# Where the parameter loads, their transposes and the router weights stand in a convolution, expert and attention kernel

## The diff under test

The first twelve weight tiles are issued ahead of the 33 parameter loads, not two. The parameter transposes go from ahead of x's to behind the first block of the input projection, and VectorE's three copies of them go behind its second block, with semaphores of their own. ScalarE builds the 42 `diag` matrices in four portions behind blocks 1 to 4, where it had five portions behind blocks 0 to 4. `rw` and `rbias` get addresses behind `diag`, which no other buffer uses while they are needed, and their four loads are issued at the start for layer 0 and after barrier 3 for layer 1.

```diff
--- before.py
+++ after.py
@@ -226,15 +226,15 @@
             return got
 
         prmA, prmB, prmC = scoped([("prmA", [P, P], F32), ("prmB", [P, P], F32), ("prmC", [P, P], F32)])
-        uT, pa, pb, ya, gb, tc, diag = scoped([
+        uT, pa, pb, ya, gb, tc, diag, rw, rbias = scoped([
             ("uT", [P, 20, T], F32), ("pa", [P, 4, CONV_A - 1 + T], F32), ("pb", [P, 4, CONV_B - 1 + T], F32),
-            ("ya", [P, 4, T], F32), ("gb", [P, 4, T], F32), ("tc", [P, 4, T], F32), ("diag", [P, len(PE_TAPS), P], F32)])
-        (xT, xe, hs, sil, aT, ye, pick, share, back, rw, rbias, lg, rs, Mt, Wt, slot, ovf_w, ovf_h, ovf_a, ovf_wt, yrow) = scoped([
+            ("ya", [P, 4, T], F32), ("gb", [P, 4, T], F32), ("tc", [P, 4, T], F32), ("diag", [P, len(PE_TAPS), P], F32),
+            ("rw", [P, KT, NR], F32), ("rbias", [P, NR], F32)])
+        (xT, xe, hs, sil, aT, ye, pick, share, back, lg, rs, Mt, Wt, slot, ovf_w, ovf_h, ovf_a, ovf_wt, yrow) = scoped([
             ("xT", [P, KT, T], F32),
             ("xe", [P, KT, QUAD, CAP], F32), ("hs", [P, DE], F32), ("sil", [P, 4, CAP], F32),
             ("aT", [P, 4, CAP], F32), ("ye", [P, TW], F32),
             ("pick", [P, NH2, QUAD, CAP], F32), ("share", [P, NH2, QUAD * CAP], F32), ("back", [P, 2, T], F32),
-            ("rw", [P, KT, NR], F32), ("rbias", [P, NR], F32),
             ("lg", [P, NH2, NR], F32), ("rs", [P, NH2, 64], F32), ("Mt", [P, NH2, NE], F32), ("Wt", [P, NH2, NE], F32),
             ("slot", [P, NH2, NE + QUAD], F32),
             ("ovf_w", [P, DE], F32), ("ovf_h", [P, 2 * DE], F32), ("ovf_a", [P, 4, P], F32), ("ovf_wt", [P, NH2, NE], F32), ("yrow", [P, NH2, D], F32)])
@@ -271,6 +271,7 @@
         lo_ready = sem("lo_ready")
         w_used = sem("w_used")
         params = sem("params")
+        prm_turned, prm_read = sem("prm_turned"), sem("prm_read")
         consts = sem("consts")
         ln_loaded = sem("ln_loaded")
         ln_used = sem("ln_used")
@@ -434,7 +435,7 @@
         STAGES = (pe_stage, act_stage, dve_stage)
         PARAM_LOADS = 6 * DEPTH + 5 + 1 + 4 + 1 + len(LN_COLUMNS)
         OVF_HALF, OVF_LOADS = 2 * KT + 8, 2 * (2 * KT + 8)
-        ROUTER_FROM, POS_FROM, MEM_FROM, FINAL_FROM = (2, 6), 9, (2, 14), len(before) + len(middle) + 2 * n_moe + len(after) - 2 * FF // TW * KG
+        ROUTER_DONE, POS_FROM, MEM_FROM, FINAL_FROM = 3, 9, (2, 14), len(before) + len(middle) + 2 * n_moe + len(after) - 2 * FF // TW * KG
 
         block = ctx.enter_context(nc.Block())
 
@@ -464,7 +465,7 @@
                 room(n)
                 sp.dma_start(tile_view(raw, slots[n], dense_of[n]), src).then_inc(raw_loaded[slots[n]], 16)
 
-            for n in range(2):
+            for n in range(RAW):
                 load(n, before[n])
             sp.wait_ge(consts, 1)
             for l in range(DEPTH):
@@ -485,7 +486,7 @@
             param(subn[:, :, :], a["diff_sub_norm_2"].partition_broadcast(P))
             assert count[0] == 16 * PARAM_LOADS
 
-            for n in range(2, len(before)):
+            for n in range(RAW, len(before)):
                 load(n, before[n])
             for layer, rest in ((0, middle), (1, after)):
                 n0 = moe_start[layer]
@@ -572,6 +573,13 @@
             lane = Lane(pool, pool_link)
             for layer in range(DEPTH):
                 norm_params(2 * layer, ("ln_mix_g", "ln_mix_b"), layer)
+                if layer == 1:
+                    for s in STAGES:
+                        pool.wait_ge(s, ROUTER_DONE)
+                pool.dma_start(rw[:, :, 0:NG], a["router_group_w"][layer].rearrange("(k p) n -> p k n", p=P)).then_inc(router_loaded, 16)
+                pool.dma_start(rw[:, :, NG:NR], a["router_expert_w"][layer].rearrange("(k p) n -> p k n", p=P)).then_inc(router_loaded, 16)
+                pool.dma_start(rbias[:, 0:NG], a["router_group_b"][layer].partition_broadcast(P)).then_inc(router_loaded, 16)
+                pool.dma_start(rbias[:, NG:NR], a["router_expert_b"][layer].partition_broadcast(P)).then_inc(router_loaded, 16)
                 if layer == 0:
 
                     pool.wait_ge(dve_stage, 1)
@@ -602,13 +610,6 @@
                         lane.link(pool.tensor_tensor(ya[:, :, :], ya[:, :, :], uT[:, 4 * j:4 * j + 4, :], ALU.add))
                     pool.tensor_tensor(ya[:, :, :], ya[:, :, :], uT[:, 0:4, :], ALU.mult).then_inc(side_conv, 1)
 
-                pool.wait_ge(dve_stage, ROUTER_FROM[layer])
-                pool.wait_ge(act_stage, ROUTER_FROM[layer])
-                pool.wait_ge(pe_stage, ROUTER_FROM[layer])
-                pool.dma_start(rw[:, :, 0:NG], a["router_group_w"][layer].rearrange("(k p) n -> p k n", p=P)).then_inc(router_loaded, 16)
-                pool.dma_start(rw[:, :, NG:NR], a["router_expert_w"][layer].rearrange("(k p) n -> p k n", p=P)).then_inc(router_loaded, 16)
-                pool.dma_start(rbias[:, 0:NG], a["router_group_b"][layer].partition_broadcast(P)).then_inc(router_loaded, 16)
-                pool.dma_start(rbias[:, NG:NR], a["router_expert_b"][layer].partition_broadcast(P)).then_inc(router_loaded, 16)
                 norm_params(2 * layer + 1, ("ln_ffn_g", "ln_ffn_b"), layer)
             pool.wait_ge(ln_used, 4)
             pool.wait_ge(dve_stage, POS_FROM)
@@ -713,19 +714,20 @@
 
 
             pe.wait_ge(consts, 4)
-            pe.wait_ge(params, 16 * PARAM_LOADS)
             pe.wait_ge(h_ready, 16)
-            pe.transpose(PS[:, 7, 0:P], prmA[:, :], ident[:, :])
-            pe.transpose(PS[:, 7, 2 * P:3 * P], prmC[:, :], ident[:, :])
-            pe.transpose(PS[:, 7, P:2 * P], prmB[:, :], ident[:, :]).then_inc(turned, 1)
             turn(x, wait=False)
             me.barrier()
 
 
             for nb in range(E_IN // TW):
                 cols_pair(TW)
+                if nb == 0:
+                    pe.wait_ge(params, 16 * PARAM_LOADS)
+                    pe.transpose(PS[:, 7, 0:P], prmA[:, :], ident[:, :])
+                    pe.transpose(PS[:, 7, 2 * P:3 * P], prmC[:, :], ident[:, :])
+                    pe.transpose(PS[:, 7, P:2 * P], prmB[:, :], ident[:, :]).then_inc(prm_turned, 1)
             me.wait(conv_in)
-            me.wait(diag_ready, E_IN // TW)
+            me.wait(diag_ready, E_IN // TW - 1)
             for i, (blk, j) in enumerate(PE_TAPS):
                 first = i == 0 or PE_TAPS[i - 1][0] != blk
                 stop = i + 1 == len(PE_TAPS) or PE_TAPS[i + 1][0] != blk
@@ -1144,7 +1146,6 @@
 
 
             me.pump(CNV - 1)
-            me.wait(turned)
             split_banks(KT)
             me.barrier()
 
@@ -1159,11 +1160,14 @@
                 last.then_inc(gemm_free[g % 2], 1)
                 if j == 1:
                     act.drain().then_inc(gate_sig, 1)
-                n_diag = len(PE_TAPS)
-                for i in range(j * n_diag // len(IN_ORDER), (j + 1) * n_diag // len(IN_ORDER)):
+                n_diag, j0 = len(PE_TAPS), max(j - 1, 0)
+                if j == 1:
+                    me.wait(prm_read)
+                for i in range(j0 * n_diag // 4, j * n_diag // 4):
                     c = 4 * PE_TAPS[i][1] + PE_TAPS[i][0]
                     last = f(diag[:, i, :], ident[:, :], ACT.Copy, scale=colB[:, c:c + 1])
-                last.then_inc(diag_ready, 1)
+                if j > 0:
+                    last.then_inc(diag_ready, 1)
             act.drain().then_inc(mix_copied, 1)
             me.pump(me.d + CNV - 1)
             me.wait(taps_done)
@@ -1516,11 +1520,7 @@
 
 
             me.pump(CNV - 1)
-            me.wait(turned)
             tt_copy = dve.tensor_copy
-            tt_copy(colA[:, :], PS[:, 7, 0:P])
-            tt_copy(colB[:, :], PS[:, 7, P:P + 4 * CONV_B])
-            tt_copy(colC[:, :], PS[:, 7, 2 * P:2 * P + LN_COLS])
             split_banks(KT)
             me.barrier()
 
@@ -1529,6 +1529,11 @@
             dve.memset(pb[:, :, 0:CONV_B - 1], 0.0)
             me.gemm_pair(KG, False)
             me.gemm_pair(KG, False)
+            me.wait(prm_turned)
+            tt_copy(colA[:, :], PS[:, 7, 0:P])
+            tt_copy(colB[:, :], PS[:, 7, P:P + 4 * CONV_B])
+            tt_copy(colC[:, :], PS[:, 7, 2 * P:2 * P + LN_COLS])
+            dve.drain().then_inc(prm_read, 1)
             me.wait(gate_sig)
             me.link(tt(pb[:, :, CONV_B - 1:], uT[:, 12:16, :], gb[:, :, :], ALU.mult))
             dve.drain().then_inc(conv_in, 1)
```

## The program it belongs to

```python
def conv_mixers(x, w_in, conv_a, conv_b_w, conv_b_bias, norm_b_g, norm_b_b, w_out):   # x: 256 x 1024
    u = x @ w_in                                          # 1024 x 2560
    a_b, a_c, a_v, b_val, b_gate = split(u)               # 512 columns each
    y_a = a_b * causal_depthwise_conv(a_c * a_v, conv_a)  # 3 taps
    g = b_val * sigmoid(b_gate)
    g = causal_depthwise_conv(g, conv_b_w) + conv_b_bias  # 31 taps
    y_b = silu(layer_norm(g, norm_b_g, norm_b_b))
    return concatenate([y_a, y_b]) @ w_out

for layer in range(2):
    mix = conv_mixers(...) if layer == 0 else stick_breaking_attention(...)
    x = layer_norm(ALPHA * x + mix, ln_mix_g[layer], ln_mix_b[layer])
    g_logits = x @ router_group_w[layer] + router_group_b[layer]      # 4 groups
    e_logits = x @ router_expert_w[layer] + router_expert_b[layer]    # 32 experts
    x = layer_norm(ALPHA * x + experts(x, g_logits, e_logits), ln_ffn_g[layer], ln_ffn_b[layer])
```

## The kernel as it stood

| what | value |
|---|---|
| median of 3 runs | 2437.04 us (2434.18 to 2437.45) |
| the profiled execution's own time | 2440.23 us |
| its span | 2438.5 us |
| TensorE busy | 2028.8 us (83%) |
| VectorE busy | 895.3 us (37%) |
| ScalarE busy | 730.4 us (30%) |
| GpSimd busy | 81.2 us (3%) |
| mean DMA rate | 236 GB/s (575.34 MB) |

### Its profile

The page is one execution under the profiler, slowest core; times in us unless marked ns, Lnnn a source line. Parts: engine busy times, 40 slices in busy tenths (PEclk is TensorE's granted clock), DMA queues, the critical chain, the costliest instruction groups (busy, mean ns, idle before and its releaser), DMA issues.

```text
span 2438.5 us, 30693 instructions
## 1 busy us (share of the span) xinstructions
PE 2028.8 (83%) x11899; PEld 1486.3 (61%) x11899; DVE 895.3 (37%) x1859; ACT 730.4 (30%) x1194; POOL 81.2 (3%) x100
## 2 busy tenths in 40 slices
PE   5878988888787779888888387997899979978997
PEld 5754544444385554444444287785888868768896
DVE  3942111111164441111111455653534546635443
ACT  4321101001134311001010244543534445435452
POOL 1900000000000000000000000000000000000000
PEclk9978999999988879999999697988999979899998
DMA  7156999999951259999999362332454533324551
GB/s 256 44 210 247 422 422 422 422 422 422 413 197 38 91 196 423 422 422 422 422 422 422 136 185 74 100 129 89 146 173 158 135 124 96 104 78 141 165 185 45
DMA packets 147037, 575.34 MB, mean 236 GB/s; under 512 B 12626, under 2 KB 24860, under 8 KB 97788
## 3 DMA queue, kind: packets, MB, share of 16 engines
q1 hardware_dynamic: 144732, 566.75, 60.9%
q0 software_dynamic: 2208, 7.28, 1.0%
HBM read 572.93 MB, written 1.05 MB: 235 GB/s over the span
## 4 chain that ended last, share of the span: by engine, by line
PE 61%; DMA 18%; DVE 8%; ACT 5%; SPq 5%; issue 2%; DVEq 0%; ACTq 0%; POOL 0%; PEldq 0%; PEld 0%; POOLq 0%
PE PS L634 57%; DMA raw_more<-in_expert_w_up_dram 11%; DMA raw<-in_expert_w_up_dram 7%; SPq L502 4%; PE PS L711 2%; DVE gb L1544 1%; DVE w_lo L1426 1%; ACT L1106 1%; ACT sp L1106 1%; ACT PS L1106 1%; PE PS L1032 1%; PE PS L968 0%; ACT w_hi L1101 0%; DMA rbias<-in_router_expert_b_dram 0%; SPq L447 0%
## 5 line engine op out<-in xcount | busy, mean ns | idle before, releaser
L1426 DVE TENSOR_TENSOR w_lo<-raw,w_hi 128x1024 fp32r<-128x1024 f32 (+3 forms) x324 | 379.6, 1179 | 391.2 <-ACT w_hi L1101 388.9
L1101 ACT ACTIVATE w_hi<-raw 128x1024 fp32r<-128x1024 f32 (+3 forms) x324 | 326.1, 1015 | 366.1 <-PE PS L634 342.9
L634 PE MATMUL PS<-ah,w_hi 128*128 128x256 f32 x1216 | 351.2, 289 | 8.5 <-DVEq L403 6.4
L634 PE MATMUL PS<-al,w_hi 128*128 128x256 f32 x1216 | 348.7, 287 | 0.0
L634 PE MATMUL PS<-ah,w_lo 128*128 128x256 f32 x1216 | 348.3, 286 | 0.0
L634 PEld LDWEIGHTS PS<-ah,w_hi 128*128 128x128 f32 x1216 | 238.2, 196 | 9.5 <-issue 9.0
L634 PEld LDWEIGHTS PS<-al,w_hi 128*128 128x128 f32 x1216 | 237.9, 196 | 0.1
L634 PEld LDWEIGHTS PS<-ah,w_lo 128*128 128x128 f32 x1216 | 237.7, 195 | 0.0
L634 PE MATMUL PS<-raw_more,xe 128*32 128x512 f32 x1024 | 136.5, 640 | 53.1 <-DMA raw_more<-in_expert_w_up_dram 53.1
L634 PE MATMUL PS<-raw,xe 128*32 128x512 f32 x1024 | 137.4, 650 | 48.3 <-DMA raw<-in_expert_w_up_dram 46.5
L634 PE MATMUL PS<-w_hi,ah 128*128 128x512 f32 (+4 forms) x408 | 159.3, 391 | 14.1 <-DVEq L403 9.8
(11 more groups left out here) (323 smaller groups left out, 2483.2 us busy)
## 6 DMA issues: line engine op xcount, KB each, us to landing
raw<-in_expert_w_up_dram SPq DMA_DIRECT2D x128, 1024.0 KB, 25.9
raw_more<-in_expert_w_up_dram SPq DMA_DIRECT2D x128, 1024.0 KB, 26.2
raw<-in_expert_w_down_dram SPq DMA_DIRECT2D x64, 1024.0 KB, 23.3
raw_more<-in_expert_w_down_dram SPq DMA_DIRECT2D x64, 1024.0 KB, 22.9
raw<-in_mlp_w_dram SPq DMA_DIRECT2D x128, 512.0 KB, 3.8
raw<-in_cross_wkv_dram SPq DMA_DIRECT2D x32, 512.0 KB, 4.2
raw<-in_odd_w_qkv_dram SPq DMA_DIRECT2D x24, 512.0 KB, 7.9
raw<-in_even_w_in_dram SPq DMA_DIRECT2D x20, 512.0 KB, 9.4
```

The lines of the kernel that those rows point to most:

```text
L634: return pe.matmul(outp, lhsT, rhs, start=start, stop=stop, skip_group_check=True)
L1101: act.activation(tile_view(w_hi, d % CNV, d), tile_view(raw, slots[n], d), ACT.Copy).then_inc(hi_ready, 1)
L1426: dve.tensor_tensor(tile_view(w_lo, d % CNV, d), tile_view(raw, slots[n], d), tile_view(w_hi, d % CNV, d), ALU.subtract).then_inc(lo_ready, 1)
```

## Measured

The kernel now needs 0.66% less time.

| | before | changed |
|---|---|---|
| median on the first chip | 2437.24 us (4 runs) | 2421.22 us (4 runs) |
| ratio, 95% interval | | 0.9934, 0.9917 to 0.9951 |
| median, measured again on another chip | 2434.63 us (11 runs) | 2424.26 us (6 runs) |
| ratio, 95% interval | | 0.9951, 0.9937 to 0.9965 |
| profiled execution, own time and span (first chip) | 2440.23 and 2438.5 us | 2417.61 and 2415.9 us |

The kernel is faster by 10 to 16 us; both intervals lie clear of 1.

The account below looks back on a forecast made before the run. The prediction took two stretches of TensorE idleness to be at stake: the load-bound opening and the bias-load wait at layer 0's router. Its sum, 10.5 + 5.4 - 1 = about 15 us, gave 2422 us, range 2415 to 2430 us.

Parts of the forecast that it names:

- 10.5 us in the opening: Opening: with twelve tiles issued in a row, the input projection starts at about 19.2 us instead of 29.71 us, 10.5 us earlier.
- 5.4 us at layer 0's router: Layer 0's router: TensorE's 5.39 us idle for the bias load, between transposes and logits, goes with loads made at the start.
- 1 us given back: Input projection and convolution: three transposes of 0.45 us and two more diagonals ahead of VectorE's convolution cost about 1 us.
- the arrival of the tiles: Opening: tiles arrive about 1.3 us apart, the sixth at 13.9 us instead of rounded at 24.37 us; projection 5.3 us behind.
- that stall: After TensorE's first block: parameter loads slowed behind 6 MB of tiles hold it 15 us or more, about 2439 us.
- Layer 1's router weights: Layer 1's router: its weights came long before they were needed, so nothing is won there.
- The expert stream: Expert stages: loads run at 422 GB/s, paced by a full ring, so an earlier first expert moves the stream too.

## Looking back

### Why the time came out as predicted, though two of its terms did not

The changed kernel took 2421.22 us against 2437.24 us, and on another chip 2424.26 us against 2434.63 us; predicted were 2422 us and a gain of 15 us, as 10.5 us in the opening, 5.4 us at layer 0's router and 1 us given back. The mechanisms are there, but the sizes of the terms are not those.

**Main cause of the measured gain: the router wait of layer 0.** With the router weights in a place of their own and loaded early, and nothing else changed, layer 0's expert picks (the matrices that open its experts) come 9.2 us earlier (188.81 to 179.59 us) and the kernel takes 2426.58 us against 2433.55 us (ratio 0.9974, 0.9963 to 0.9984). In the full change picks come 10.2 and 11.1 us earlier in two traces, so beside the router's gain the opening brings only the 1.0 to 1.9 us by which the convolution ends earlier. That share is small only because the halves hinder each other: with the opening changed and the router loads left where they were, the picks also come 9.2 us earlier (179.64 us), and the kernel takes 2424.20 us against 2433.55 us. Either half alone brings almost what both bring together.

**The step that failed: the arrival of the tiles.** It was predicted that twelve tiles issued in a row arrive 1.35 us apart, the sixth at 13.9 us, and the projection starts at 19.2 us, 10.5 us earlier. It started at 26.49 us, 3.2 us earlier. The spacing came from two rounding steps of the kernel before, read while GpSimd's queue had hardly begun (between 5 and 8 us it took 7.7% of the DMA engines' time). In the opening GpSimd issues 1 MB of layer norm rows at 5.3 us, and the change itself puts the router weights behind them. The router's loads are made of rows of 16 to 128 bytes: in four microseconds GpSimd's queue took 55.8% of the DMA engines' time for 0.17 MB, and the total rate fell from 391 to 184 GB/s. With the router loads held until six tiles are rounded the projection starts at 21.66 us; with all of GpSimd's loads held it starts at 18.79 us, beside the 19.2 us predicted, and the kernel takes 2414.86 us against 2433.55 us. So the arithmetic of the opening was right for a kernel without GpSimd's loads: those rows stood in the same timeline and were not put into the sum. One half of the change took back 4.8 us of what the other half could have brought: by the ratios, the router's half alone gave 0.26% and the opening's half alone 0.48%, together 0.74%, and the whole change gave 0.66% and 0.49% in its two measurements; the intervals are too wide to settle this by the times, and the traces carry it, with 4.8 us beside the first trace of the change and 5.8 us beside the second.

The Trainium skill says so in "DMA: Bandwidth & Descriptors", under "Issuing engines are not separate DMA queues": loads of SyncE and GpSimd run on the same 16 DMA engines and interleave. By that rule the opening had to share, and the trace agrees (GpSimd's queue at 55.8% and SyncE's at 46.9% of the same engines' time). The same page, under "Why small descriptors are slow (HBM only)", gives each packet a fixed overhead on top of its bytes; the 184 GB/s beside 391 GB/s at equal busy share agree with that in direction, and no run here separates how much of it is that overhead.

**The term that was too small: the router.** The idle time of 5.39 us ahead of layer 0's logits was read rightly and went. But the 32 logit products behind it took 3.6 to 3.9 us instead of 7.06 us: TensorE went from its transposes straight on, and the granted clock was at 2.4 GHz for most of them, where after the 5.4 us pause it was 1.2 GHz for all. That is another 3.2 to 3.5 us, and with 0.4 us in ten short products behind them the router's half is worth 9.2 us, not 5.4; the prediction did not count it. The windows that show it (clock 0.50 over the logits) could have been asked for before. It is no rule that products without a pause ahead of them run fast: layer 1's logits had none in any trace and took 6.69 us in six of seven.

**What held.** It was feared that the parameter loads (29 of them, where the prediction counted 33), now behind twelve tiles, would stall TensorE after its first block. The last of them was issued at 30.65 us, and at 40.44 us, behind the first block, the transposes ran without a wait, so that stall did not come. Layer 1's router weights had long been there in the kernel before, and nothing was won, as foreseen. The price of the new transposes and of two more diagonals was put at 1 us. Between the projection's start and the end of the convolution the lead shrank from 3.22 to 1.86 us in the first trace of the change and from 2.23 to 0.99 us in the second, and by 0.4 to 1.6 us in the five traces with the new opening. Most of that spread is the first block of the projection, which took 13.0 to 14.2 us in them and 13.5 us before (25.04 us for two blocks less 11.52 us for one at full pace), as its first products ran at 0.21 us apiece and the later ones at 0.12 us. With that taken off, 0.9 us is left in each of the five, 0.33 us of it the three transposes. The expert stream moved with its first expert: from layer 0's picks to layer 1's, the change's two traces took 687.3 and 690.7 us and the kernel before 692.2 us.

**What stays open.** The first traces of the two kernels are 22.6 us apart, and the medians 16.0 and 10.4 us, where 10 to 11 us stand at layer 0's picks. Of the 11.5 us behind the picks, 10 us can be located, all of it in products of the same number and code that ran faster or slower:

- Layer 1's logits took 3.77 us in the first trace of the change and 6.69 us in the second, in the kernel before and in the four other traces: 2.9 us.
- Layer 1's first experts were 2.3 us shorter in the first trace of the change than in the kernel before, whose time the second trace repeats.
- Two groups of 16 products in the cross attention took the kernel before 6.75 and 5.29 us and all six others 5.2 to 5.4 and 3.73 us: 3.1 us.
- The first expert of layer 0 took 5.67 us for 32 products in the kernel before and 3.64 us in the change, and the picks' lead had grown by 1.7 us 42 us later. With the router wait put back it took 5.65 us, so this may be one more effect of the wait; but that kernel's stretch to layer 1's picks was no longer than the others', and so it is not shown.

The first three, 8.3 us together, are scatter between executions and not the change's. Only for the logits was the clock read (0.89 and 0.50 over them). The Trainium skill's "TensorE: Matmul & The Clock Gate", under "What's actually happening", calls the number of slow matmuls variable from run to run, and these two traces agree.

By the traces the change is thus worth 10 to 11 us at layer 0's picks and up to 1.7 us behind them, not 15. The predicted total was met by luck: two errors, 8 us too much in the opening and 4 us too little at the router, go against each other, and the scatter made up the rest on the first chip (16.0 us) and not on the second (10.4 us).

### What to carry to other kernels

Before moving a load forward, list everything that any engine has in flight at that time: a load that costs nothing where it waited can cost the critical tiles several microseconds, above all when it is made of short rows. When a wait on TensorE's path is priced, look at the granted clock of the work behind it: if it is low there, the wait may be worth more than its length, as here, and a run with the wait alone removed tells. And check the terms of a sum one by one with half of the change each, since a total can fit with two terms wrong, and since two halves of a change can hinder each other.

### What the runs showed of the hardware that was not expected

Router loads of 0.16 MB in short rows delayed the sixth weight tile by 4.9 us, more than the 1 MB of layer norm rows in 4 KB rows did (2.8 us). The layer norm rows cost about their bytes: 1.05 MB at the 391 GB/s of the opening is 2.7 us. The router's 0.16 MB would be 0.4 us by that count and cost over ten times as much. SyncE needed 17.04 us to issue twelve tile loads, where two took 0.97 us (10.53 us for the twelve with GpSimd's loads held), so the parameter loads behind them started at 18.37 us. A pause of 5.4 us cost TensorE 3.4 us more in the 32 products behind it, 7.06 us against 3.61 us with the router loads made early and nothing else changed. The same instructions of the same kernel ran at 2.4 GHz in one execution and at 1.2 GHz in another, worth 3 us in one place.
